# Product-key layers: head 0 of tile 0 computed ahead of the rest, with a shorter first selection

### Which function is being tuned?

```python
def peer_ffn(h, q_w, subkey1, subkey2, expert_u, expert_v):
    ...
        q = (xc @ q_w).reshape(TOKEN_CHUNK, PEER_HEADS, 2, PEER_HALF)
        s1 = jnp.einsum('thd,hnd->thn', q[:, :, 0], subkey1).astype(jnp.float32)
        s2 = jnp.einsum('thd,hnd->thn', q[:, :, 1], subkey2).astype(jnp.float32)
        v1, i1 = lax.top_k(s1, PEER_TOPK)
        v2, i2 = lax.top_k(s2, PEER_TOPK)
        cand = (v1[..., :, None] + v2[..., None, :]).reshape(TOKEN_CHUNK, PEER_HEADS, PEER_TOPK * PEER_TOPK)
        top_s, top_c = lax.top_k(cand, PEER_TOPK)
        e1 = jnp.take_along_axis(i1, top_c // PEER_TOPK, axis=-1)
        e2 = jnp.take_along_axis(i2, top_c % PEER_TOPK, axis=-1)
        expert = e1 * PEER_KEYS + e2
        g = jax.nn.softmax(top_s, axis=-1)
        u = jnp.take(expert_u, expert, axis=0)
        act = jax.nn.gelu(jnp.einsum('thkd,td->thk', u, xc).astype(jnp.float32), approximate=False)
        w = (g * act).astype(xc.dtype)
        return jnp.einsum('thk,thkd->td', w, jnp.take(expert_v, expert, axis=0))
```

### Which lines change?

The norm of a product-key layer is finished tile by tile. TensorE computes the two queries of head 0 for tile 0 first, ScalarE copies them, and the scores of tile 0 follow; tile 1 comes after. VectorE makes a first selection (`select_eight`) that takes the best 8 of each key set and the best 8 of their 64 sums; the full selection of the same unit runs again afterwards for the other 8. The natural-layout norm of tile 0 moves behind that first selection, that of tile 1 to batch 11; the selections of units 1 and 2 move behind the products of batches 1 and 3. Query weights 3 to 5 are loaded at once into row places 13 and 14, which GpSimd uses only after query 5. ScalarE takes exp and gelu of batch 0 ahead of the copies of head 2, and its diagonals ahead of those of head 3; the exp of the next unit moves from the first batch of a unit to the second.

```diff
@@ class Norm
-    def __init__(self, core, ctx, name, gain, mod=None, plain=False):
+    def __init__(self, core, ctx, name, gain, mod=None, plain=False, by_tile=False):
...
+        self.order = [(n // 2, n % 2) if by_tile else (n % 2, n // 2) for n in range(2 * NT)]
...
         for n in range(2 * NT):
-            t, cols = n % 2, slice(n // 2 * BANK, (n // 2 + 1) * BANK)
+            t, g = self.order[n]
+            cols = slice(g * BANK, (g + 1) * BANK)
...
@@ stage_peer
-        norm = Norm(core, ctx, name("norm"), d[f"peer{layer}_g"], mod=2 * layer + 1, plain=True)
+        norm = Norm(core, ctx, name("norm"), d[f"peer{layer}_g"], mod=2 * layer + 1, plain=True, by_tile=True)
...
@@ -1812,6 +1815,23 @@
         R = sb("rows", [P, PLACES, 2 * D])
         gate, tmp = coef[:, 0, :], coef[:, 1, 0:BANK]
 
+        BORROW = (3, 6)
+        FIRST_LENT = PLACES - 2
+
+        def q_place(b):
+
+            if BORROW[0] <= b < BORROW[1]:
+                n = b - BORROW[0]
+                return R[:, FIRST_LENT + n // 2, n % 2 * D:(n % 2 + 1) * D]
+            return wraw[:, b % 3, :]
+
+        def q_arrived(b):
+
+            if BORROW[0] <= b < BORROW[1]:
+                return lent_landed[b - BORROW[0]], 16
+            return w_landed[b % 3], 16 * (b // 3 - (b >= BORROW[1])) + 16
+
+        lent_landed = [sem(f"q_lent_landed{k}") for k in range(BORROW[1] - BORROW[0])]
         w_landed, sub_landed = [sem(f"q_landed{k}") for k in range(3)], [sem(f"sub_landed{k}") for k in range(4)]
         w_used, q_taken = (sem(n) for n in ("q_used", "q_taken"))
         coef_landed, h_natural, sc_done, sc_taken, ch = (sem(n) for n in ("coef_landed", "h_natural", "sc_done", "sc_taken", "pick_chain"))
@@ -1821,6 +1841,7 @@
         out_taken, out_chain, half_out = sem("out_taken"), sem("out_chain"), sem("half_out")
         landed = [sem(f"rows_landed{s}") for s in range(PLACES)]
         eight_chosen = sem("eight_chosen")
+        q_first, q_first_taken, sc_first, sc_first_taken = (sem(n) for n in ("q_first", "q_first_taken", "sc_first", "sc_first_taken"))
         Q = lambda b: core.psum[:, 4 + b % 4, 0:SEQ]
         S = lambda h: core.psum[:, h % 2, :]
         Y = lambda t, c: core.psum[:, 2 + 2 * t + c, :]
@@ -1831,29 +1852,53 @@
                 norm.load(sp)
                 view = d[f"peer{layer}_q"].rearrange("(k p) c -> p k c", p=P)
                 rows = d["mod_rows"][2 * layer + 1]
-                for b in range(N2):
-                    wait_past(sp, w_used, b - 2)
-                    sp.dma_start(wraw[:, b % 3, :].rearrange("p (k c) -> p k c", k=KD), view[:, :, b * P:(b + 1) * P])\
-                      .then_inc(w_landed[b % 3], 16)
+
+                def load_q(b):
+                    if b >= BORROW[1]:
+                        sp.wait_ge(w_used, b - 2 if b >= BORROW[1] + 3 else b - 5)
+                    sp.dma_start(q_place(b).rearrange("p (k c) -> p k c", k=KD), view[:, :, b * P:(b + 1) * P]).then_inc(q_arrived(b)[0], 16)
+
+                def load_sub(b):
                     wait_past(sp, sc_done, b // 2 - 1)
                     sp.dma_start(subT[:, b % 4, :], d[f"peer{layer}_sub"][:, b, :]).then_inc(sub_landed[b % 4], 16)
-                    if b == 1:
-                        for n, row in enumerate((d[f"peer{layer}_g"], rows[0:D], rows[D:2 * D])):
-                            sp.dma_start(coef[:, n, :], row.partition_broadcast(P)).then_inc(coef_landed, 16)
-                        sp.dma_start(iota16[:, :], d["c_iota"][:, 0:TOPK]).then_inc(const_landed, 16)
+
+                load_q(0)
+                load_q(1)
+                load_sub(0)
+                load_sub(1)
+                load_q(2)
+                load_q(3)
+                sp.dma_start(iota16[:, :], d["c_iota"][:, 0:TOPK]).then_inc(const_landed, 16)
+                for n, row in enumerate((d[f"peer{layer}_g"], rows[0:D], rows[D:2 * D])):
+                    sp.dma_start(coef[:, n, :], row.partition_broadcast(P)).then_inc(coef_landed, 16)
+                load_q(4)
+                load_q(5)
+                load_sub(2)
+                load_sub(3)
+                for b in range(6, 9):
+                    load_q(b)
+                load_sub(4)
+                load_sub(5)
+                load_sub(6)
+                load_sub(7)
+                for b in range(9, N2):
+                    load_q(b)
+                    if b % 2:
+                        load_sub(b - 1)
+                        load_sub(b)
                 sp.wait_ge(h_natural, NT)
                 sp.dma_start(gate, rows[2 * D:].partition_broadcast(P)).then_inc(gate_landed, 16)
 
             @block.tensor
             def _(pe):
                 norm.pe(pe)
-                norm.hT_done(pe)
 
                 def query(b):
-                    pe.wait_ge(w_landed[b % 3], 16 * (b // 3) + 16)
+                    pe.wait_ge(*q_arrived(b))
                     wait_past(pe, q_taken, b - 3)
+                    w = q_place(b)
                     for k in range(KD):
-                        ins = pe.matmul(Q(b), wraw[:, b % 3, k * P:(k + 1) * P], norm.hT[:, k, :], start=k == 0, stop=k == KD - 1)
+                        ins = pe.matmul(Q(b), w[:, k * P:(k + 1) * P], norm.hT[:, k, :], start=k == 0, stop=k == KD - 1)
                     ins.then_inc(w_used, 1)
 
                 def scores(h):
@@ -1889,7 +1934,33 @@
                         elif j % PARTS == 2:
                             scores(h)
 
-                for h in range(AHEAD):
+                def query_tile(b, t):
+                    pe.wait_ge(w_landed[b], 16)
+                    tok = slice(t * P, (t + 1) * P)
+                    for k in range(KD):
+                        if k % 4 == 0:
+                            pe.wait_ge((norm.hT_dve, norm.hT_act)[k // 4], t + 1)
+                        ins = pe.matmul(Q(b)[:, tok], wraw[:, b, k * P:(k + 1) * P], norm.hT[:, k, tok], start=k == 0, stop=k == KD - 1)
+                    return ins
+
+                def scores_tile(t):
+                    for a in range(2):
+                        pe.wait_ge(sub_landed[a], 16)
+                    for a in range(2):
+                        j = 2 * a + t
+                        ins = pe.matmul(S(0)[:, j * P:(j + 1) * P], qT[:, a, t * P:(t + 1) * P], subT[:, a, :], start=True, stop=True)
+                    return ins
+
+                for b in range(2):
+                    query_tile(b, 0).then_inc(q_first, 1)
+                pe.wait_ge(q_first_taken, 2)
+                scores_tile(0).then_inc(sc_first, 1)
+                for b in range(2):
+                    query_tile(b, 1).then_inc(w_used, 1)
+                pe.wait_ge(q_taken, 2)
+                pe.wait_ge(sc_first_taken, 1)
+                scores_tile(1).then_inc(sc_done, 1)
+                for h in range(1, AHEAD):
                     query(2 * h)
                     query(2 * h + 1)
                     scores(h)
@@ -1936,7 +2007,7 @@
                 def batch(j):
                     gelu(j)
                     diagonals(j)
-                    if opens(j) and unit(j) + 1 < UNITS:
+                    if j < FULL and j % PARTS == 1 and unit(j) + 1 < UNITS:
                         exp(unit(j) + 1)
 
                 def later(j):
@@ -1948,12 +2019,30 @@
                         elif j % PARTS == 2:
                             take_scores(h)
 
-                for h in range(AHEAD):
-                    take(2 * h)
-                    take(2 * h + 1)
-                    take_scores(h)
+                def first_scores(t):
+                    return sc[:, 0:2, t, :], S(0).rearrange("p (a t c) -> p a t c", a=2, t=NT)[:, :, t, :]
+
+                for b in range(2):
+                    act.wait_ge(q_first, b + 1)
+                    act.copy(qT[:, b, 0:P], Q(b)[:, 0:P]).then_inc(q_first_taken, 1)
+                act.wait_ge(sc_first, 1)
+                act.copy(*first_scores(0)).then_inc(sc_first_taken, 1)
+                for b in range(2):
+                    act.wait_ge(w_used, b + 1)
+                    act.copy(qT[:, b, P:], Q(b)[:, P:]).then_inc(q_taken, 1)
+                act.wait_ge(sc_done, 1)
+                act.copy(*first_scores(1)).then_inc(sc_taken, 1)
+                take(2)
+                take(3)
+                take_scores(1)
                 exp(0)
-                for j in range(BATCHES):
+                gelu(0)
+                take(4)
+                take(5)
+                take_scores(2)
+                diagonals(0)
+                later(0)
+                for j in range(1, BATCHES):
                     batch(j)
                     later(j)
                 core.root_table(act)
@@ -1970,6 +2059,8 @@
                         if i == 0 and k == 8:
                             pool.wait_ge(chosen, 1)
                         m = i * TOPK + k
+                        if m == FIRST_LENT:
+                            pool.wait_ge(w_used, BORROW[1])
```

(66 more changed lines are left out.)

### What did one profiled run look like?

How to read it: one execution, slowest core, us unless ns; L and a number is a source line. 1 busy time by engine, 2 the same in 40 slices (tenths; PEclk the granted TensorE clock), 3 DMA queues, 4 the chain that set the end, 5 groups by cost and what they waited for, 6 DMA issues and landing times. The chain is left out here.

```text
span 2299.4 us, 20305 instructions
## 1 busy us (share of the span) xinstructions
PE 1856.5 (81%) x6462; PEld 995.9 (43%) x6462; DVE 1309.3 (57%) x3175; ACT 616.2 (27%) x1400; POOL 739.2 (32%) x707
## 2 busy tenths in 40 slices
PE   5997889959777888877868788998788886777777
PEld 3555323329555444323323337756544432332333
DVE  4465300037267566676676646545756667677664
ACT  3353111124622222222221214542222222222222
POOL 1000144410104443543534420330444344444542
PEclk9998899979999999998989897998999988898989
DMA  8853999957649999999999977552999999999997
GB/s 299 313 189 134 388 399 399 402 199 227 237 145 354 410 409 411 421 422 421 421 421 412 421 291 250 183 187 85 359 409 409 411 421 422 421 421 421 418 421 292
DMA packets 211847, 786.03 MB, mean 342 GB/s; under 512 B 29244, under 2 KB 89404, under 8 KB 145949
## 3 DMA queue, kind: packets, MB, share of 16 engines
q0 software_dynamic: 85408, 547.20, 57.9%
q1 hardware_dynamic: 126332, 237.53, 28.7%
HBM read 806.56 MB, written 13.98 MB: 357 GB/s over the span
## 5 line engine op out<-in xcount | busy, mean ns | idle before, releaser
L1877 PE MATMUL psum<-peer_rows,peer_diag 128*128 128x512 f32 x2048 | 962.8, 629 | 246.3 <-ACT peer_diag L1933 246.2
L1975 POOL DMA_INDIRECT peer_rows<-in_peer_uv,peer_expert x512 | 578.5, 1130 | 878.0 <-PE psum L1877 679.3
L2078 DVE CUSTOM_DVE_ANT_0 peer_rows<-peer_rows,peer_norm_h 128x1024 f32<-128x1024 f32 x512 | 619.6, 1224 | 421.0 <-DMA peer_rows<-in_peer_uv,peer_expert 420.6
L1877 PEld LDWEIGHTS psum<-peer_rows,peer_diag 128*128 128x128 f32 x2048 | 405.8, 202 | 786.9 <-issue 491.8
L1933 ACT ACTIVATE peer_diag<-ident,peer_weight 128x128 f32<-128x128 f32 x512 | 164.9, 390 | 728.2 <-DVE peer_weight L2088 691.8
L1222 PE MATMUL psum<-moe_ring,moe_W 128*64 128x512 f32 x640 | 143.7, 594 | 16.8 <-DMA moe_ring<-in_moe_w,moe_piece_i 10.8
L1856 PE MATMUL psum<-peer_norm_hT,peer_q_raw 128*128 128x256 f32 x512 | 127.0, 407 | 19.9 <-DMA peer_q_raw<-in_peer_q 16.7
L1856 PEld LDWEIGHTS psum<-peer_norm_hT,peer_q_raw 128*128 128x128 f32 x512 | 104.4, 207 | 46.7 <-DMA peer_q_raw<-in_peer_q 22.5
L1298 POOL COPY moe_W<-moe_X 128x512 f32 x40 | 24.4, 622 | 249.0 <-issue 194.9
L1222 PEld LDWEIGHTS psum<-moe_ring,moe_W 128*64 128x64 f32 x640 | 46.2, 137 | 110.7 <-issue 110.5
L1926 ACT ACTIVATE peer_dots<-peer_dots 128x4 f32<-128x4 f32 (+1 forms) x140 | 28.6, 204 | 243.8 <-DVE peer_dots L2078 243.5
(11 more groups left out here) (444 smaller groups left out, 2252.0 us busy)
## 6 DMA issues: line engine op xcount, KB each, us to landing
moe_ring<-in_moe_w SPq DMA_DIRECT2D x192, 512.0 KB
mix_mod_w<-in_mod_w SPq DMA_DIRECT2D x32, 768.0 KB, 6.9
peer_q_raw<-in_peer_q SPq DMA_DIRECT2D x32, 512.0 KB
fox_w_raw<-in_fox_in SPq DMA_DIRECT2D x32, 512.0 KB
mix_w_raw<-in_w_in SPq DMA_DIRECT2D x24, 512.0 KB
lru_mod_w<-in_mod_w SPq DMA_DIRECT2D x16, 768.0 KB
fox_mod_w<-in_mod_w SPq DMA_DIRECT2D x16, 768.0 KB, 7.0
lru_in_raw<-in_lru_in SPq DMA_DIRECT2D x22, 512.0 KB
```

Of the source, the lines that this page charges most:

```text
L1877: ins = pe.matmul(Y(t, c), diag[:, j % 2, k, :], R[:, place_of(m), D + c * BANK:D + (c + 1) * BANK], start=m % PICKS == 0, stop=m % PICKS ...
L1975: pool.indirect_dma_start(R[:, place_of(m), :], None, uv, bass.IndirectOffsetOnAxis(ap=expert[:, t, at:at + 1], axis=0))\
L2078: dve.tensor_tensor_reduce(here, here, norm.h[:, t, :], 1.0, 0.0, ALU.mult, ALU.add, dots[:, t, at:at + 1]).then_inc(dotted, 1)
```

### What were the times without the change?

| | before |
|---|---|
| median of three runs | 2300.52 us |
| profiled execution | 2301.22 us |
| its span | 2299.4 us |
| TensorE busy | 1856.5 us (81%) |
| VectorE busy | 1309.3 us (57%) |
| ScalarE busy | 616.2 us (27%) |
| GpSimd busy | 739.2 us (32%) |
| software DMA queue (row fetches) | 547.20 MB, 57.9% of 16 engines |
| hardware DMA queue | 237.53 MB, 28.7% of 16 engines |

### Did it help?

The edit saved 0.59% of the run time.

The changed kernel takes 2286.72 us in the median of six runs (2281.12 to 2293.9), the kernel before 2299.73 us (2298.0 to 2301.63): a ratio of 0.9941, interval 0.9925 to 0.9957, so 13 us less. Its six runs fall into two groups, three at 2281 to 2283 us and three at 2291 to 2294 us; the profiled execution, at 2293.9 us with a span of 2292.1 us, is of the upper one.

A forecast was written before the change was run, and what follows sets the result against it. The prediction took the DMA engines to bound both product-key layers while rows are fetched. It counted 6.5 us gained in the last layer and 4.5 in the earlier one, 11 us together, giving 2289 us, between 2281 and 2296.

The forecast's parts named there:

- The prediction's account: Both product-key layers: DMA engines full while rows flow (share 1.01, 422 GB/s); only empty DMA time before the fetches is winnable.
- The chain to the first fetch: Both layers, queries of head 0 through scores and selection to the first row fetch: it leaves about 8 us earlier.
- The part from the copied scores to the fetch: Last layer, end of score copy to first fetch: 4 us instead of 6.4, with 64 sums instead of 256.
- Queries of tile 0 for both halves of head 0: Last layer, head 0 queries with tile 0 alone: about 6 us in place of 9.2 for both tiles.
- The empty time that must remain: Before the first rows: 2 to 3 us idle DMA remain, so 6.5 of 9.2 and 4.5 of 5.5 us count.
- The later refills look safe: After fetches begin: 15 places of 1.05 MB hold about 37 us of transfers, more than second selection, exp and diagonals need.
- The strongest way to the other side: Repeated unit 0 selection and late unit 1 selection leave places dry 8 us per layer: 2306 us; chance of slower 0.05.

### Why was the prediction right, and where its parts were not?

Predicted were 2289 us, between 2281 and 2296; measured were 2286.7 us, 13.0 less than before. The direction was right, and so was the mechanism of the gain. That the size fits so well is in part luck, for two reasons. Two errors of opposite sign met: more empty DMA time was filled than was counted, and part of it was lost again later. And the six runs of the changed kernel lie in two groups, 2281 to 2283 us and 2291 to 2294 us; their median falls between the two, where no run lies. Over ten runs of the same kernel the median is 2283.8 us.

**The main cause.** The kernel is 13 us faster because some 17 us of DMA time that stood empty ahead of and around the first fetches are now used, less what later holes give back in some executions. While rows of experts are fetched the DMA engines are full, before and after the change (421 to 422 GB/s), so only DMA time that was empty can be won. Before the change the engines stood empty for about 9.5 us from 1600 to 1620 us, ahead of the last layer's first rows, and for 0.46 x 10 + 0.08 x 10 = 5.4 us from 690 to 710 us in the earlier layer. After it their share is at least 1.02 in the stretches of 8 to 10 us at both places. Steps of 2 us, over the first 110 us of each layer, find more of it than stretches of 10 us do. Here each step counts what its share lacks to 1, in the profiled execution of each kernel, beside the length of the two layers:

| kernel | two layers, us | empty DMA time, us | the layers without it, us |
|---|---|---|---|
| before | 1411.7 | 19.7 | 1392.0 |
| changed, with holes (2293.9 us) | 1408.4 | 18.4 | 1390.0 |
| changed, without holes (2284.7 us) | 1395.2 | 2.1 | 1393.1 |
| changed, subkeys of head 2 loaded earlier | 1393.2 | 2.5 | 1390.7 |
| the same, head 0 for both tiles at once | 1398.1 | 6.4 | 1391.7 |
| the same, old first selection | 1396.1 | 3.4 | 1392.7 |
| the same, both of these | 1405.4 | 12.9 | 1392.5 |
| the same, query weights 3 to 5 loaded late | 1417.6 | 21.2 | 1396.4 |

Seven of the eight layer pairs differ by 18.5 us, and without their empty DMA time by 3.1: the change is worth the empty DMA time that it fills, some 17 us in the layers when no hole opens later. The eighth kernel is about 4 us longer than its empty time says; why stays open. The prediction's account (the engines bound by DMA, the gain before the first fetch) was this one, and it held.

**The chain to the first fetch: right.** It was estimated to shorten by 8 us; it shortened by 10.1 us in the last layer and 8.6 in the earlier one. The part from the copied scores to the fetch was put at 4 us and took 1598.42 - 1594.36 = 4.1. Queries of tile 0 for both halves of head 0 were put at 6 us and took 4.1; the granted clock was higher there than before (0.81 of full speed from 1588 to 1592 us against 0.54 from 1600 to 1604), so part of that may be the clock.

**The empty time that must remain: too large.** The sum said that 2 to 3 us of idle DMA must remain before the first rows, and counted 11 of 9.2 + 5.5 = 14.7 us. The traces of the changed kernel show no such rest: only about 1 us per layer stayed empty, at its very start, as in every kernel of the table. With query weights 3 to 5 loaded as late as before and everything else kept, 4.2 and 4.8 us stayed empty in the first 28 us of the two layers, so it is these early weights that closed the gap. Against some 17 us filled, the forecast counted about 6 us too few.

**"The later refills look safe": wrong.** The step counted the second selection, exp and diagonals against 37 us of transfers, but not the loads. The subkeys of head 2 were issued behind three blocks of query weights, and after the fetches had begun. In the profiled execution at 2293.9 us TensorE waited 30.8 us for them, the first values came 54 us after the first fetch, and the engines were empty for 4.5 us in the earlier layer and 11.0 in the last one: all but 3 us of the gain was given back in the layers. With these subkeys loaded ahead of the weights, into two more buffers, the first values came after 25.2 us, no later stretch was empty, and the kernel took 2282.8 us, no run above 2283.7. Over ten runs the changed kernel was four times above 2288 us and six times below 2285. Of the two executions that were profiled, the one at 2293.9 us had the empty stretches, and the one at 2284.7 us, where the subkeys came in time, had none. In these two the wait makes the difference; that it does so in the other eight fits the times and is not shown.

**The strongest way to the other side: right place, wrong cause.** It was feared that the places run dry because the first selection is repeated and that of unit 1 comes late. The places did run dry, but VectorE had its selection 11 us before ScalarE could write the first diagonals. With the same late selections and early subkeys GpSimd did wait 9.0 us for the selection of unit 1, but the transfers already issued kept the DMA engines full meanwhile (share 1.02 to 1.03 from 1620 to 1640 us).

**What carries the gain.** Neither half gives all of it. With the early loads and the old, long chain (the later selections and copies stay changed) the kernel took 2293.6 us (0.9974 of before); with the short chain and query weights 3 to 5 loaded as before, 2304.4 us (1.0025, slower than before); with both, and early subkeys, 2282.8 us (0.9926). An earlier fetch is of use only when what the engines need next is already on its way: in the kernel without the early weights, queries 5 and 6 waited 18.5 and 9.5 us. The prediction gave the early weights no gain of their own and saw no loss without them. Of the chain, computing tile 0 first is worth 5.9 us by the medians (2288.7 us without it, and no run of either kernel lies among the other's), the short selection between 0 and 2. ScalarE's order was not undone by itself, so what it is worth stays open; the diagonals of the first batch still stood behind the copy of head 2's scores and waited there.

### What carries over to other kernels?

Ahead of a phase that fills the DMA engines, count the gain in empty DMA time, not in how much sooner the phase begins: 6 to 7 us of later start in each of two layers cost 5.9 us in all when other loads filled the gap. Then list what the engines still have to wait for after the phase has begun, and issue these loads before it, the smallest and first needed ahead of the large; blocks of 64 KB queued behind 1.5 MB gave back up to 13 us. An earlier start without its loads can be slower than a late one (2304.4 us against 2299.7 to 2300.9 before the change).

### What did the runs show of the hardware?

While rows were fetched, the two DMA queues moved equal numbers of packets. The queues of the changed kernel from 1624 to 1628 us (packets, MB, share of 16 engines):

```profile
q0 software_dynamic: 213, 1.51, 92.7%
q1 hardware_dynamic: 213, 0.11, 9.2%
```

213 packets went through each, but a packet of the fetches holds about 7 KB and one of the weights about 0.5 KB. So the queue of the weights moved 0.11 MB in 4 us, some 27 GB/s, while 1.19 MB had gone through it in the 4 us before the first rows (1596 to 1600 us). The Trainium skill, "DMA: Bandwidth & Descriptors", section "Queues, rings and completion order", says that each engine goes round the queues by packets; the trace agrees, with equal counts. At this rate a block of query weights of 0.52 MB needs, as an estimate, about 19 us, so a load that is not through when the rows begin comes late. The four layers of the two profiled executions of the changed kernel (at 2293.9 and at 2284.7 us), in order of how long before the first fetch the load of query weights 6 was issued:

| issued before the first fetch | TensorE's wait for subkeys | empty DMA time in a later hole |
|---|---|---|
| 0.45 us (2293.9, last layer) | 30.8 us | 11.0 us |
| 1.26 us (2293.9, earlier layer) | 25.2 us | 4.5 us |
| 1.77 us (2284.7, last layer) | 18.9 us | none |
| 2.64 us (2284.7, earlier layer) | 17.7 us | none |

The sooner the rows set out, the longer the subkeys took. That some 1 to 2 us decide whether the places run dry is read from these four layers alone; no run set this lead by itself.

The four waits go with one moment more closely: when SyncE issued the second of the two subkey blocks of head 2. In the last layer of the execution with holes its issue of the first block ran for 13.4 us:

```profile
1602.49 13.40 SPq L1863 DMA_DIRECT2D peer_subT<-in_peer_sub  x1
```

In its earlier layer it ran for 7.7 us, and in the execution without holes for 0.6 and 0.7 us. So the second block was issued 17.5 us (last layer) and 11.8 us after the first fetch in the execution with holes, and 4.7 and 4.8 us after it in the one without. From that issue it took 28.5 to 29.8 us in all four layers until TensorE went on. Why the issue lasts so long in one execution and not in the other is not shown; the scores that it waits for were done at 1598.6 us, before it began.
